# The small transfers of the S5 parameters, issued between the page loads of the latent sample attention

## The edit

`s5_loads` becomes a generator: it gives control back after each group of its transfers. The sync engine advances it by one group after the pages of each step from step 4 on, and sends what is left behind the last step. There are 23 groups: two of three transfers (eigenvalues, steps), four of one (B), 16 of two (C), and one of two (the last constants); they follow the pages of steps 4 to 26. The same 44 transfers are sent in the same order; the buffers, semaphores and all other engines' programs stay as they are.

```diff
@@ s5_loads @@
                     sp.dma_start(f["lam"][rows, i], a[key][0].rearrange("(k r) n -> r n k", r=2)[r], allow_slow_non_contiguous=True).then_inc(f["s_lam"], 16)
                 sp.dma_start(f["ldt"][rows], a["s5_log_dt"][0].rearrange("(k r) -> r k", r=2)[r].partition_broadcast(SN), allow_slow_non_contiguous=True).then_inc(f["s_lam"], 16)
+                yield
             for r in range(2):
                 rows = slice(r * SN, (r + 1) * SN)
                 for i, key in enumerate(("s5_b_re", "s5_b_im")):
                     sp.dma_start(f["b"][rows, i], a[key][0].rearrange("(k r) n q -> r n k q", r=2)[r]).then_inc(f["s_b"], 16)
+                    yield
             for i, key in enumerate(("s5_c_re", "s5_c_im")):
                 for k in range(NPAIR):
                     sp.dma_start(f["c"][SC * (k % 8):SC * (k % 8 + 1), i, k // 8, :].rearrange("p (r n) -> p r n", r=2),
                                  a[key][0, 2 * k:2 * k + 2].rearrange("r p n -> p r n")).then_inc(f["s_c"], 16)
+                    if k % 2:
+                        yield
             sp.dma_start(f["steps"][:], a["c_steps"].partition_broadcast(P)).then_inc(f["s_c"], 16)
             sp.dma_start(f["d"][:], a["s5_d"][0].rearrange("g p -> p g"), allow_slow_non_contiguous=True).then_inc(f["s_c"], 16)
+            yield
@@ mla_sample, block.sync @@
                 new_rows(0)
+                later = s5_loads(sp)
                 for m in range(1, NN):
...
                     if h == 2 and has(b + 1):
                         new_rows(b + 1)
-                s5_loads(sp)
+                    if m >= NSG:
+                        next(later, None)
+                for _ in later:
+                    pass
```

## What the kernel has to compute

```python
def even_mixer(x, pos, w, mla_past, s5_h0):
    ...
    rows = jnp.concatenate([mla_past, new_rows], axis=1)
    kpos = jnp.arange(rows.shape[1], dtype=jnp.int32)
    o_lat = mla_core(q_lat, q_rope, rows[..., :MLA_KV_LORA], rows[..., MLA_KV_LORA:], pos, kpos)
    o_a = jnp.einsum('bthc,chv->bthv', o_lat, w_uv).reshape(B, T, MLA_WIDTH)
    y5, h_last = s5_scan(u, s5_h0, lam_re, lam_im, log_dt, b_re, b_im, c_re, c_im, d_skip)
    ...
```

## Baseline

| | us |
|---|---|
| median of three runs | 2812.53 (2803.53 to 2821.51) |
| profiled execution | 2806.16 |
| span in the profile | 2804.3 |
| TensorE busy in the span | 2394.0 (85%) |
| VectorE busy | 1241.4 (44%) |
| ScalarE busy | 798.1 (28%) |
| GpSimd busy | 160.4 (6%) |

### Its profile

The page is one execution under the profiler, slowest core; times in us unless marked ns, Lnnn a source line. Parts: engine busy times, 40 slices in busy tenths (PEclk is TensorE's granted clock), DMA queues, the critical chain, the costliest instruction groups (busy, mean ns, idle before and its releaser), DMA issues. The chain is left out here.

```text
span 2804.3 us, 72576 instructions
## 1 busy us (share of the span) xinstructions
PE 2394.0 (85%) x27446; PEld 1593.5 (57%) x27446; DVE 1241.4 (44%) x3427; ACT 798.1 (28%) x1660; POOL 160.4 (6%) x312
## 2 busy tenths in 40 slices
PE   6999888889999455998999965666989999999998
PEld 3556455556666253444545665655666666666644
DVE  2122254545455492211101034545666667677634
ACT  1011244433333221001111000003655555555500
POOL 0000000001111010000000000000111111111000
PEclk9999999989999767998999967889999999999999
DMA  5000200047777505116010558874254343433132
GB/s 189 26 18 14 74 1 1 1 142 231 222 220 216 73 15 161 45 56 232 35 54 27 146 177 269 269 221 115 87 166 114 117 130 108 123 115 107 65 120 81
DMA packets 313030, 321.39 MB, mean 115 GB/s; under 512 B 72571, under 2 KB 290091, under 8 KB 312364
## 3 DMA queue, kind: packets, MB, share of 16 engines
q1 hardware_dynamic: 252172, 257.01, 30.4%
q10 hardware_dynamic: 60512, 59.73, 7.1%
HBM read 289.59 MB, written 30.27 MB: 114 GB/s over the span
## 5 line engine op out<-in xcount | busy, mean ns | idle before, releaser
L2253 PE MATMUL bank<-cm_room 64*64 64x80 f32 (+1 forms) x6656 | 156.8, 258 | 86.8 <-issue 74.5
L2253 PEld LDWEIGHTS bank<-cm_room 64*64 64x64 f32 x6656 | 147.4, 157 | 95.2 <-issue 90.7
L2055 PE MATMUL bank<-cm_room 128*128 128x512 f32 (+1 forms) x512 | 200.1, 552 | 0.0
L321 PE MATMUL bank<-ev_hT,ev_w 128*128 128x384 f32 (+1 forms) x576 | 177.9, 469 | 6.1 <-ACT zaT L258 6.1
L2346 DVE COPY cm_room<-cm_room 128x512 f32<-128x512 f32 x256 | 120.5, 596 | 121.1 <-DMA cm_room<-cache_nsa_kv 69.0
L2677 PEld LDWEIGHTS bank<-va,np_pT 128*64 128x64 f32 x4224 | 133.0, 139 | 64.5 <-issue 61.0
L967 PE MATMUL bank<-ident,ms_pg 128*128 128x128 f32 x1024 | 131.1, 281 | 31.0 <-DMA ms_pg<-cache_mla 23.6
L2654 PE MATMUL bank<-kT,np_q 64*128 64x512 f32 (+3 forms) x768 | 147.2, 500 | 10.9 <-DMA np_q<-qT_scratch 9.1
L2055 PEld LDWEIGHTS bank<-cm_room 128*128 128x128 f32 x512 | 97.5, 191 | 99.4 <-issue 90.6
L321 PEld LDWEIGHTS bank<-ev_hT,ev_w 128*128 128x128 f32 x576 | 110.5, 194 | 66.7 <-ACT zaT L258 6.5
L2677 PE MATMUL bank<-va,np_pT 128*64 128x65 f32 x4224 | 146.3, 226 | 0.1
(11 more groups left out here) (531 smaller groups left out, 3969.9 us busy)
## 6 DMA issues: line engine op xcount, KB each, us to landing
pages_room<-cache_nsa_kv SPq DMA_DIRECT2D x512, 128.0 KB, 2.3
ms_pg<-cache_mla SPq DMA_DIRECT2D x388, 144.0 KB, 2.8
cm_room<-cache_nsa_kv ACTq DMA_DIRECT2D x272, 128.0 KB, 3.8
cm_room<-cache_nsa_kv SPq DMA_DIRECT2D x240, 128.0 KB, 3.9
ms_pg<-cache_mla ACTq DMA_DIRECT2D x124, 144.0 KB, 2.9
ev_w<-w_in_even SPq DMA_DIRECT2D x8, 768.0 KB, 11.2
cm_room<-w_in_odd SPq DMA_DIRECT2D x24, 256.0 KB, 6.4
ev_x<-x_prompt SPq DMA_DIRECT2D x8, 512.0 KB, 7.2
```

Source lines behind the costliest of these rows:

```text
L321: t = nc.tensor.matmul(bank[:, f, :widths[x3]], w[:, k, col:col + P], hT[:, x3 % 2, k, :widths[x3]], start=k == 0, stop=k == KD - 1)
L2055: t = nc.tensor.matmul(bank[:n, f, 0:hi - lo], hT[:, i // 3 % 2, k, at:at + n], wt[:, k, lo:hi], start=k == 0, stop=k == KD - 1)
L2253: t = nc.tensor.matmul(out(blk)[kind * HD:(kind + 1) * HD], phi[blk * BLK:(blk + 1) * BLK, kind, x, :], rows(kind, blk, x), start=x == 0, ...
```

## A guess before measuring

The sync transfer queue was taken to pace the sample attention. Adding 23 to 43 us, less 8.2 us of waits, against 12.3 us of tail gained gives 3 to 23 us longer, likeliest 12: 2824 us, range 2802 to 2842.

## On the chip

Change in run time: +0.98%.

The changed kernel took 2843.24 us (median of 5 runs, 2830.51 to 2846.66), the kernel before 2812.53 us. The ratio is 1.0098, 95% interval 1.0076 to 1.0119: slower by 1.0%, some 28 us by the ratio (the two medians alone lie 30.7 us apart).

What follows compares the result with a forecast made beforehand.

Steps and rivals of the forecast that it cites:

- The queue has hardly any slack: Sample attention, 32 steps: the page-sending queue needs about 10.3 us a step and waited only 8.2 us for free buffers.
- The tail is worth at most 12.3 us: Between the attention's last output and the S5 part: removing the parameters' tail gains 12.3 us at most, 0.4% of the time.
- The last pages leave 15 to 35 us later: End of the attention's page sending: 23 to 43 us of transfers go in, 8.2 us of waits give way.
- the likeliest loss of 12 us: Whole kernel: 3 to 23 us longer after the 12.3 us gained, likeliest 12.
- The first ten: First ten parameter transfers took 26.9 us, part of it blocked by their own small pieces; unblocked they would be 7 us.
- The strongest other side: Attention stage: TensorE, not the queue, sets the pace, pages' lead absorbs each delay, the whole tail is saved, 2800 us.

## Afterwards

### Why the direction was right and the size was not

**The main cause.** The sync engine's queue was the pacer of this stage, and the change put its work into that queue. Sending 12 pages and reading their numbers took 10.0 to 10.4 us in an unhindered step, where a step took 10.7 us on average (330.2 us for 31 steps); in the whole stage the queue waited 8.2 us for a free buffer before the change and 1.3 us after it. The stretch from its first to its last page grew from 330.2 to 371.0 us, against 11.4 us saved behind it. That it is the queue's lack of time is shown by leaving out its range check of the page numbers, about 2.9 us a step: with that room, and with the two log_dt transfers sent once the last pages had landed, spreading the other 42 left the kernel at 0.9921 of the kernel before (0.9949 with the check alone left out); with the check in place the same spreading cost time, 1.0059. This swing, from -0.0028 to +0.0059, is about 24 us. So of the change's loss of 0.0098 some 0.0059, or 17 us, is what the other 42 transfers cost in the full queue, after the shorter tail is counted.

**The second cause.** The two transfers of log_dt (the S5 scan's time steps; 4 KB each, single elements of 4 bytes) nearly stopped the page traffic of both queues while they were under way. Taking only these two out of the spread, and sending them once the last pages had landed, took the kernel from 1.0098 to 1.0059 of the time before, 11 us; without the range check from 0.9987 to 0.9921, 19 us. Sent right behind the last pages, without that wait, they held up the pages still under way, and the time stayed at 1.0091. The timeline of TensorE in the changed kernel, around the first of them, which was sent at 633.27 us, shows the harm.

```profile
637.30 1.06 PE L976 MATMUL bank<-ident,ms_pg 128*128 128x128 f32 x8 [0.81 <-ACT ms_kT L1125]
648.90 1.97 PE L976 MATMUL bank<-ident,ms_pg 128*128 128x128 f32 x8 [10.54 <-DMA ms_pg<-cache_mla]
```

TensorE stood 10.54 us without pages, and the next eight products took 1.97 us in place of 1.06 us. The view by stretches of the changed kernel (length, busy time of TensorE, its weight loads, VectorE, ScalarE and GpSimd, then granted clock, transfer engines' share, GB/s) shows both:

```profile
632.00:638.00 6.00, 5.11 (x67) 3.34 (x68) 1.73 (x5) 1.44 (x3) 0.59 (x2) 1.00 0.55 97
638.00:644.00 6.00, 0.36 (x4) 0.12 (x2) 0.65 (x1) 0.73 (x2) 0.00 (x0) 0.75 0.10 16
644.00:650.00 6.00, 1.10 (x5) 1.10 (x6) 0.00 (x0) 0.00 (x0) 0.29 (x1) 0.50 0.77 229
650.00:656.00 6.00, 6.00 (x55) 3.94 (x54) 2.02 (x6) 1.26 (x3) 0.88 (x3) 0.61 0.96 227
656.00:662.00 6.00, 6.00 (x78) 4.42 (x77) 3.04 (x7) 2.28 (x5) 0.29 (x1) 1.00 0.05 2
```

From 638 to 644 us the transfer engines moved 16 GB/s at a share of 0.10; while TensorE stood, the granted clock fell to 0.50, the lower level of 1.2 GHz; over the next 6 us, in which TensorE was busy throughout, it was 0.61, and then full again.

**Point by point.**

- *The queue has hardly any slack: about 10.3 us a step, 8.2 us of waits in all.* Right, as the kernel before without the range check shows: 89.8 us of waits appeared, and the time fell to 0.9949 (0.9928 to 0.9969).
- *The tail is worth at most 12.3 us.* Right: 46.0 us became 34.6 us, 11.4 us saved.
- *The last pages leave 15 to 35 us later.* This step failed, in its size: they left 40.8 us later, counted from the first page, and so the likeliest loss of 12 us became some 28 us by the ratio, at the upper end of the range of 2802 to 2842 us (the median of 2843.24 us lies just above it). The term was built as issue time of 23 to 43 us less 8.2 us of waits. The issue time itself was near its lower end: the 44 transfers' own lengths in the queue's timeline add up to 25.6 us, and the waits gave way as said. What was missing, put at nothing, is that the pages behind the transfers take longer to send: 7.5 us more than in the same two steps before behind log_dt, and 13 us behind the pairs of C. Issues of 25.6 us, less 6.9 us of waits, plus these two make some 39 of the 40.8 us.
- *The first ten are "blocked by their own many small pieces".* The blocking was seen, but it was counted as time of the queue that sends them, when it falls on the pages: steps 4 to 6 grew by 13.5 us, 12 pages taking 11.23 and 9.39 us to send.
- Behind pairs of C the pages were held as well. In the 16 steps that follow a pair (11 to 26) sending the twelve pages took 111.2 us in all, and 98.0 us in the same steps before: 13 us that the prediction put at nothing. In ten of these steps one page takes 1.1 to 1.6 us in place of 0.33 us. In the changed kernel, the timeline of the sync queue and the queues' traffic from 733 to 735 us read:

```profile
733.35 1.63 SPq L907 DMA_DIRECT2D ms_pg<-cache_mla  x1
```

```profile
q1 hardware_dynamic: 415, 0.42, 73.9%
q8 instruction: 1, 0.02, 5.0%
```

  The second line of traffic is a fetch of instructions, one packet of 16 KB, which comes about once a step; such a packet stands beside each of these ten holds. That the queue waits there for its own program is read from this coincidence, and no run isolated it. The pairs of C are not needed for a hold: with only the ten large transfers spread, steps 11 to 14, which follow no transfer but pages and new rows, have four holds of 1.1 to 1.4 us, each beside such a packet. With the check left out the twelve pages of the same steps took 6.07 to 6.45 us although the pairs of C were there.
- *The strongest other side: TensorE sets the pace and pages have enough lead.* It did not hold, with 50.3 us of waits for pages after the change in place of 23.6 us. Once the check is left out its first half holds (the queue of the kernel before then waits 89.8 us for buffers); that the whole tail is then saved in time, no run shows.

The Trainium skill's page "DMA: Bandwidth & Descriptors", section "Issuing engines are not separate DMA queues", says that transfers started by different engines run on the same 16 transfer engines, and that a second issuer saves only the sequencer's time, "usually small relative to the DMA itself". The trace agrees on the first: a transfer on the sync queue held up ScalarE's pages. On the second the measurement differs here: 0.50 us a page and some 4 us for the numbers made the sequencer's time the pace of the stage.

### What to carry to other kernels

Before moving transfers "into the gaps" of a loop, ask whether the queue that sends them has gaps: add up its issues and register reads against the step, and look at how long it waits for buffers, since neither counts as busy. A tail behind a full queue is worth only what lies past the last engine's end (12 of 43 us here), while the same transfers in the loop cost their whole issue time and what they hold up. A transfer that behaves as log_dt did here (some 14 us from sending to landing for 4 KB) belongs where nothing else is in flight; look at each small transfer's landing time, as its size doesn't tell. A queue gets room more cheaply by dropping work per page, such as a range check, than by moving work about: here the check alone was worth 0.0051 of the time.

### What the hardware showed that was not expected

The transfer of log_dt, 4 KB in 4-byte elements, held up 1.5 MB of others. The traffic of the changed kernel from 636 to 643 us, while the first log_dt transfer was under way (line by line: share in tenths over 40 slices; then packets, MB and share of 16 engines for the sync engine's queue and ScalarE's):

```profile
DMA  1100000000000000000000000000000000001012
...
q1 hardware_dynamic: 746, 0.00, 4.7%
q10 hardware_dynamic: 28, 0.03, 1.3%
```

In 7 us the sync engine's queue moved 746 tiny packets at a share of 4.7%, less than one engine of sixteen, and ScalarE's queue 28 packets, although pages stood in both (in a stretch of 7 us of that stage some 1.5 MB move, by the 215 to 229 GB/s of the kernel before). In the kernel before, with no more pages to move, the same kind of transfer ran just as slowly: 742 packets in the 7 us from 921 us at a share of 4.6%. So it was slow by itself, and the 16 transfer engines were mostly idle meanwhile.

Small elements alone don't explain it. The four transfers of the eigenvalues are 4 KB in 4-byte elements as well, and in the kernel that sends log_dt last, once the pages have landed, they landed 2.9 to 3.5 us after they were sent. The sync engine's queue while two of them were under way there, from 625 to 627.5 us:

```profile
q1 hardware_dynamic: 2139, 0.06, 51.7%
```

In the program log_dt differs in that all 64 partitions read the same 16 numbers; whether that made it slow, no run isolates.

In a queue that hardly ever waits, ten pages in 16 steps were held for 1.1 to 1.6 us in place of 0.33 us, each beside an instruction fetch. The Trainium skill's page "Runtime: NRT & Kernel Launch", section "Instruction fetch mechanics", describes blocks of 16 KiB fetched over a queue of the sequencer's own, the cost mostly hidden; the packets of that size are there in the trace, and if the holds are theirs, they were not hidden in this stage.
